# Two weight chunks under way in the dense stages, and list and table stores moved between expert turns

**Trace summary.** One profiled execution on the slowest core, in us unless ns is written; L12 is line 12 of the kernel. 1 busy time (PEld: TensorE's weight loads), 2 busy tenths in 40 slices (PEclk: granted clock), 3 DMA queues, 4 the chain that ended last, 5 costly groups with the idle time before them and its releaser, 6 DMA issues.

```text
span 2490.2 us, 32221 instructions
## 1 busy us (share of the span) xinstructions
PE 2256.0 (91%) x10226; PEld 1838.4 (74%) x10226; DVE 1797.7 (72%) x2065; ACT 1330.3 (53%) x1623; POOL 246.3 (10%) x338
## 2 busy tenths in 40 slices
PE   5999999996999999998579999999999999999950
PEld 4888878874788887886458888888878778777740
DVE  4588865325488967233668889898988888888857
ACT  4122253233222234222358888888788888877842
POOL 1000000000000000000411211112111111111100
PEclk8999999998999999999689999999999999999985
DMA  8333324316433322433899999999999999999987
GB/s 237 88 98 102 102 81 164 119 51 221 114 101 101 99 87 80 183 102 140 247 258 369 368 370 389 382 381 365 388 379 375 361 376 371 356 381 359 378 361 299
DMA packets 308898, 608.84 MB, mean 244 GB/s; under 512 B 15000, under 2 KB 130524, under 8 KB 281566
## 3 DMA queue, kind: packets, MB, share of 16 engines
q1 hardware_dynamic: 290686, 531.12, 61.4%
q0 software_dynamic: 16992, 68.51, 8.7%
q10 hardware_dynamic: 1152, 8.39, 0.8%
HBM read 569.28 MB, written 45.49 MB: 247 GB/s over the span
## 4 chain that ended last, share of the span: by engine, by line
PE 71%; DMA 11%; DVE 6%; issue 4%; ACT 3%; SPq 3%; POOL 1%; DVEq 0%; POOLq 0%; ACTq 0%
PE ps L1542 22%; PE ps L1544 22%; PE ps L1543 22%; DMA raw_more<-in_exp_w 7%; PE ps L1537 3%; SPq L423 3%; ACT w_hi L958 2%; DMA extra_d<-tab_i 1%; DMA ye_a<-yd 1%; DVE hid L1423 1%; DMA spare_d<-ident 1%; DMA raw<-in_exp_w 1%; DVE w_lo L1436 1%; DVE xT_lo L1414 1%; POOL list_d L684 1%
## 5 line engine op out<-in xcount | busy, mean ns | idle before, releaser
L1542 PE MATMUL ps<-w_hi,xT_hi 128*128 128x512 f32 x1024 | 409.4, 400 | 13.7 <-DVE w_lo L1436 12.1
L1544 PE MATMUL ps<-w_hi,xT_lo 128*128 128x512 f32 x1024 | 401.9, 392 | 0.0
L1543 PE MATMUL ps<-w_lo,xT_hi 128*128 128x512 f32 x1024 | 401.4, 392 | 0.0
L1038 DVE TENSOR_TENSOR w_lo<-raw,w_hi 128x1024 fp32r<-128x1024 f32 x176 | 209.1, 1223 | 231.2 <-ACT w_hi L756 230.6
L1542 PE MATMUL ps<-act_hi,w_hi 128*128 128x512 f32 x896 | 353.6, 395 | 8.4 <-DVE w_lo L1038 8.4
L1436 DVE TENSOR_TENSOR w_lo<-raw_high,w_hi 128x1024 fp32r<-128x1024 f32 x256 | 308.1, 1224 | 70.4 <-ACT w_hi L958 61.5
L1543 PE MATMUL ps<-act_lo,w_hi 128*128 128x512 f32 x896 | 350.5, 391 | 0.0
L1544 PE MATMUL ps<-act_hi,w_lo 128*128 128x512 f32 x896 | 350.4, 391 | 0.0
L756 ACT ACTIVATE w_hi<-raw 128x1024 fp32r<-128x1024 f32 x176 | 180.5, 1057 | 293.2 <-PE ps L1544 293.2
L1436 DVE TENSOR_TENSOR w_lo<-raw,w_hi 128x1024 fp32r<-128x1024 f32 x256 | 303.7, 1222 | 45.6 <-ACT w_hi L958 38.8
L1436 DVE TENSOR_TENSOR w_lo<-raw_more,w_hi 128x1024 fp32r<-128x1024 f32 x256 | 307.5, 1222 | 38.0 <-ACT w_hi L958 30.1
(11 more groups left out here) (275 smaller groups left out, 3106.9 us busy)
## 6 DMA issues: line engine op xcount, KB each, us to landing
raw<-in_exp_w SPq DMA_DIRECT2D x128, 1024.0 KB, 18.1
raw_more<-in_exp_w SPq DMA_DIRECT2D x128, 1024.0 KB, 16.9
raw_high<-in_exp_w SPq DMA_DIRECT2D x128, 1024.0 KB, 20.4
raw<-in_w_in SPq DMA_DIRECT2D x56, 1024.0 KB, 5.6
raw<-in_w_out SPq DMA_DIRECT2D x32, 1024.0 KB, 5.1
x_in<-in_x SPq DMA_DIRECT2D x8, 1024.0 KB, 12.4
mid<-in_x POOLq DMA_DIRECT2D x2, 4096.0 KB, 14.4
x_d<-mid POOLq DMA_DIRECT2D x8, 1024.0 KB, 5.3
```

Of the source, the lines that this page charges most:

```text
L1038: tt(w_lo[:, s, :], raw[:, c % RAW, j * UNIT:(j + 1) * UNIT], w_hi[:, s, :].bitcast(F32), ALU.subtract).then_inc(lo_ready, 1)
L1542: mm(out_, s_hi, m_hi, start=start, stop=False)
L1543: mm(out_, s_hi, m_lo, start=False, stop=False)
L1544: return mm(out_, s_lo, m_hi, start=False, stop=stop)
```

**Old kernel.**

| quantity | before |
|---|---|
| median of 3 runs | 2486.0 us |
| the profiled execution, its own time | 2491.68 us |
| its span | 2490.2 us |
| TensorE busy | 2256.0 us (91%) |
| VectorE busy | 1797.7 us (72%) |
| ScalarE busy | 1330.3 us (53%) |
| GpSimd busy | 246.3 us (10%) |
| HBM read, written | 569.28 MB, 45.49 MB |

**Reference program.**

```python
def reference(x, ...):                          # x: (1, 1024, 2048) float32, one layer
    h = rms_norm(x, norm_mix)
    proj = h @ w_in                             # 2048 -> 3584
    ya = pool_mixer(xa, ...)                    # four causal pooling windows
    yb = sgu_mixer(xb, ...)                     # chunked spatial gating
    yc = conv_mixer(xc, ...)                    # depthwise conv of 31 taps, layer norm, pointwise
    x = x + concatenate([ya, yb, yc]) @ w_out   # 2048 -> 2048
    h2 = rms_norm(x, norm_ffn)
    x = x + hier_moe(h2, ...)                   # 4 groups x 8 experts: top 1 group, top 2 experts
    return rms_norm(x, norm_final)

# one expert, for the tokens routed to it:
#   (silu(xblk @ w1[e]) * (xblk @ w3[e])) @ w2[e]     w1, w3: 2048 x 512, w2: 512 x 2048
```

**Patch.** SyncE's wait in the dense stages asks for four more splits (`FREE_RAW // 2` is 4, two for each chunk), so that a chunk is loaded once the chunk two before it is split. GpSimd gathers the rows of expert 2 ahead of the lists, and stores the list of tile t (two indirect stores) at the end of turn t + 1, t = 0 to 7. The table's stores follow, with turn 9 between its way out and its way back in. The wait for all list stores stands behind the loop. The wait for `x1_stored` is gone.

```diff
             def load(turn, c, source):
-                sp.wait_ge(lo_ready, 8 * turn + 2 * c + 2)
+                sp.wait_ge(lo_ready, 8 * turn + 2 * c + 2 + FREE_RAW // 2)
...
-            pool.wait_ge(r_dest, 1)
-            for t in range(NT):
+            pool.wait_ge(m_xtr, 8)
+            pool.tensor_copy(ix_tok[:, :], tok_i[:, :, 2]).then_inc(m_ix, 1)
+            pool.wait_ge(m_ix, 3)
+            gather(2, slice(2, 3))
+            gathered(2)
+            def turn_of(i):
+                pool.wait_ge(m_xtr, 4 * i + 8)
+                pool.tensor_copy(ix_tok[:, :], tok_i[:, :, one(i + 2)]...).then_inc(m_ix, 1)
+                pool.wait_ge(m_ix, 2 * i + 2)
+                apart(pool)
+                gather(i + 2, one(i + 2))
+                pool.tensor_copy(ix_asg[:, :], slot_i[:, :, one(i - 1)]...).then_inc(m_ix, 1)
+                pool.wait_ge(m_ix, 2 * i + 3)
+                scatter(i - 1, one(i - 1))
+                gathered(i + 2)
+                scattered(i - 1)
+            def list_tile(t):
                 for k in range(2):
                     index = dest_i[:, t, k:k + 1].bitcast(U32)
                     pool.indirect_dma_start(list_d, ..., asg_i[:, t, k:k + 1], ...).then_inc(listed, 16)
+            pool.wait_ge(r_dest, 1)
+            for t in range(NT):
+                turn_of(t + 1)
+                list_tile(t)
             pool.wait_ge(tab_ready, 1)
             for r in range(2):
                 pool.dma_start(extra_d[r, :]..., tab_i[0:16, r:r + 1]).then_inc(tab_out, 16)
+            turn_of(NT + 1)
             pool.wait_ge(tab_out, 32)
             for r in range(2):
                 pool.dma_start(row_i[0:1, r, :], extra_d[r:r + 1, :]).then_inc(tab_in, 16)
-            pool.wait_ge(x1_stored, HALVES * (D // BANK) * 16)
+            with pool.Fori(NT + 2, E - 2) as i:
+                turn_of(i)
             pool.wait_ge(listed, 2 * NT * 16)
-            ... (the gather for expert 2 and the loop of turns 1 to 29 stood here)
```

More of the change, by code:

```diff
@@ L678, in _, with one @@
                 gathered(i)
-            pool.wait_ge(r_dest, 1)
-            for t in range(NT):
+            pool.wait_ge(m_xtr, 8)
[3 more added lines that the diff above has]
+            gathered(2)
+            def one(i):
+                return slice(i, i + 1) if type(i) is int else bass.ds(i, 1)
+            def turn_of(i):
+                pool.wait_ge(m_xtr, 4 * i + 8)
+                pool.tensor_copy(ix_tok[:, :], tok_i[:, :, one(i + 2)].rearrange("p b o -> p (b o)"))\
+                    .then_inc(m_ix, 1)
+                pool.wait_ge(m_ix, 2 * i + 2)
+                apart(pool)
+                gather(i + 2, one(i + 2))
+                pool.tensor_copy(ix_asg[:, :], slot_i[:, :, one(i - 1)].rearrange("p b o -> p (b o)"))\
+                    .then_inc(m_ix, 1)
+                pool.wait_ge(m_ix, 2 * i + 3)
[3 more added lines that the diff above has]
+            def list_tile(t):
                 for k in range(2):
```

**After the run.** The kernel needs nearly the same time, 0.23% less.

| | before | after |
|---|---|---|
| median | 2485.46 us (20 runs) | 2480.7 us (20 runs, 2476.05 to 2489.29) |
| ratio, with its 95% interval | | 0.9977 (0.9967 to 0.9986) |
| the profiled execution, its own time | 2491.68 us | 2480.74 us |
| its span | 2490.2 us | 2479.3 us |
| TensorE busy | 2256.0 us | 2255.6 us |

The kernel is 0.23% faster, 4.8 us by the medians. The two profiled executions lie 10.9 us apart, more than that: the one of before lies 6.2 us over its median.

A forecast was written before the change was run, and what follows sets the result against it. It took TensorE's own pace as the bound in early expert turns and DMA late in the loop. Its sum was 2486 - 6 (expert 2's wait, net) - 6 (dense stages) = 2474 us, expected between 2460 and 2488.

The forecast's parts named there:

- The wait for expert 2's rows goes: TensorE's second wait on GpSimd, 13.8 us, should vanish with the gather ahead of the lists: 14 us.
- Half to two thirds of it comes back later, as the small stores meet the weight loads: In eight expert turns with little spare DMA time, half to two thirds of the 14 us is lost, 6 us kept.
- The ground given for it, that DMA is the bound late in the loop at 36.7 us a turn: Late expert turns: eight take 1994.92 to 2288.53, 36.7 us each, the chain through weight loads; early turns 35.7 us, TensorE's pace.
- Rows of x land sooner with two weight chunks under way: Start of each dense half: holding back two of four competing chunks cuts TensorE's 32.0 us wait, 6 us over both halves.
- The strongest way to a slower kernel: List stores slow weight loads in eight turns by about 3 us each, uncovered by the ring: 24 against 14 won, 2496 us.

**Why the prediction was right on the wait and wrong on the dense stages.**

- **The wait for expert 2's rows goes (forecast 14 us).** Right. TensorE's two waits on GpSimd, 23.1 us, are down to one of 9.1 us, and it enters the second expert turn 16.4 us earlier, 15.1 us of that gained since the first.
- **Half to two thirds of it comes back later, as the small stores meet the weight loads (forecast 6 us kept).** Somewhat too high, but not excluded: with GpSimd's work moved and the dense stages as before, the kernel took 0.9985 of the kernel before (0.9968 to 1.0001), 2.3 us less by the medians, and up to 8 us are possible. The way it comes back was as forecast: DMA engines that were full already (share 1.03 to 1.04) moved 359 GB/s with two list stores in each expert turn where they move 370 without, the ring of weights ran dry, and turns 9 to 13 took 16 us more than their 35.7 us each. In the profiled executions that was the whole lead, not half to two thirds of it: at turn 14 the changed kernel was 0.3 us ahead, and the one with GpSimd's work alone moved was 4.6 us behind.
- **The ground given for it, that DMA is the bound late in the loop at 36.7 us a turn.** Right for that trace, where ScalarE waited 66.5 us for weight chunks from 1760 to 2400 us, but wrong as a pace that the weight loads set. With the list stores and the table's transfers left out, the changed kernel held 35.6 to 36.0 us a turn to turn 29 and took 2464.5 us against 2489.6 us of the kernel before beside it. The kernel before without them took 2468.7 us against 2490.4 us and lost its late slow turns as well. The bulk transfers alone keep pace with TensorE; what they can't afford is the small stores beside them.
- **Rows of x land sooner with two weight chunks under way (forecast 6 us).** This is the step that failed and put the sum at 12 us where 4.8 us were measured. With the new wait in the dense stages alone the kernel took 2490.24 us against 2489.6 us, ratio 0.9999 (0.998 to 1.0017). The prediction read TensorE's wait of 32.0 us on VectorE's `x_in` as a wait for the transfer, held up by weight chunks. It was a wait for the norm: square on ScalarE, scale on VectorE, tile after tile. The rows of x were issued ahead of the weight chunks and landed after 15.3 us (median) with four chunks under way and after 15.1 us with two. In the first 62 us ScalarE waited for no transfer in either, and TensorE's wait went only from 32.0 to 30.4 us.
- **The strongest way to a slower kernel (list stores slow eight turns by 3 us each, 2496 us).** It didn't come with pairs of stores. The time was close to what a burst does, but that is chance, as the path is another: with all 16 list stores at the end of turn 1 the kernel took 2495.5 us, with a new wait of over 9 us for gathered rows.

The main cause of the small gain is this: the small transfers of the lists and the table cost some 20 us of the kernel in either place, since the full DMA engines move fewer weights while they are under way. Left out of the kernel before they gave 21.7 us (13 to 28 us by the interval); left out of the changed kernel they took its ratio from 0.9977 to 0.9879, 24 us, or 22.9 us by the medians of two runs on one chip, of which the one with the stores lacks the new wait in the dense stages. Before, this showed as a wait of TensorE of 13.8 us and slow turns late in the loop; after, as slow expert turns 9 to 13, 16 us in all. The change moved the price and cut little from it.

The Trainium skill, page "DMA: Bandwidth & Descriptors", section "Specifications", asks for at least 512 B a transfer for line rate and says that below this the engine does a read-modify-write. The list elements are of 4 B and the trace agrees in kind: the 35 us with the old burst moved 150 GB/s at a DMA share near 1, those without it 316. But the small packets themselves took 0.9% of the engines' time there, and the weight packets 96.9%; and leaving out lists and table takes away 640 of the 15,000 packets under 512 B, so being small isn't the whole reason. The same page, section "Queues, rings and completion order", says that each DMA engine takes the queues that have work in turn. That fits weight chunks of SyncE's queue landing after 32.0 us and not 6.2 us while list stores of GpSimd's queue were under way, though the turns of the small packets by themselves, 0.9%, are too short for it. Why a weight packet takes longer beside them stays open.

Left open is how much of the kernel before's loss after turn 14, 11 us against the changed one, belongs to the kernel. It is tied to the stores, as it is gone without them. But the execution with the dense stages' wait alone has the same stores in the same place, and lost 5 us after turn 12 against an even 35.7 us a turn, where the kernel before lost 12 us; so its size and place differ between executions, and the 11 us shouldn't be read as the effect of the change. The 4.8 us between the medians are not located either: in the profiled executions the changed kernel's lead was down to 0.3 us at turn 14, so there the whole gain lies in these later turns.

**What to carry to other kernels.**

Where DMA engines are full and a deep ring of loads hides it, small stores are paid in stalls some turns later, and moving them moves the stall. Their price isn't in their bytes or in the time of their own packets, but in what the other transfers lose; to see it, leave the store out once. Whether fewer or larger stores would cost less was not tried here. Before a wait for an engine is put down to its input's transfer, look at whether that engine itself waits for a transfer, and at when the transfer was issued.

**What the runs showed that was not expected.**

- 2,048 list elements of 4 B, 8 KB in all, and a table of 128 B cost about 20 us of a kernel that moves 609 MB: 21.7 us in the old place, 24 us by the ratios in the new one. They are 640 of 308,898 packets. Leaving out the list stores alone brought the changed kernel to 0.9937 of before, leaving out both to 0.9879.
- The same 16 list stores cost 11 us more in one burst than as eight pairs (1.0021 against 0.9977).
- The small packets' own time was 0.9% of the DMA engines' in the 35 us of the old burst, while the rate fell to 150 GB/s from 316: it is the weight packets that took longer.
- The cost shows up late: seven of the eight pairs of list stores, issued from 1301 to 1520 us, went by with turns of 35.7 us, and the slow turns, 9 to 13, began at 1528 us, as the ring of 12 chunks ran dry.
